# Output projection, memory queries and memory attention of an encoder layer as one pass over the token tiles

## The diff under test

The three phases become one, `token_pass`, and the same 16 tiles go through it once. Iteration n holds the output projection and the queries of tile n, the attention and the product with w_mem_o of tile n-1, and the router logits of tile n-2. All split weights (w_out, w_mem_q, w_mem_o) stay in SBUF; the raw ones arrive in buffers that are used for other things later. x1 is held for two tiles only. The queries are made with tokens on the partitions, so that the factor of the token's norm and that of the head's norm become one factor per token and head, which ScalarE applies as the scale of the exponential; norm_mem_g goes into the weight w_mem_q, and mem_q_norm_g into the keys. The queries are turned by four transposes per tile. The loops are unrolled, and most per-tile buffers are single. The five gate tiles are freed with the mixer.

The diff, cut to its core (the three old functions, shown above, are removed whole):

```diff
+        g, gk, gq, gain = p.sb("g", [P, KD]), p.sb("gk", [P, 1]), p.sb("gq", [P, 1]), p.sb("gain", [P, 1])
...
+            dve.tensor_tensor(gain[:], gk[:], gq[:], ALU.mult).then_inc(gain_ready, 1)
+            dve.wait_ge(gain_ready, 1)
...
-                dve.scalar_tensor_tensor(out=mkT[:, h], in0=raw[:, h], scalar=gk[:, 0:1], in1=inv[:, h],
+                dve.scalar_tensor_tensor(out=mkT[:, h], in0=raw[:, h], scalar=gain[:, 0:1], in1=inv[:, h],
                                          op0=ALU.mult, op1=ALU.mult).then_inc(k_ready, 1)
...
-def output_projection(nc, a, k, s, x1, rstd, w, early):
+def token_pass(nc, a, k, s, out, mkT, mv, aff, w):
...
+    LAST = TILES - 1
+    with Phase(nc, "token") as p:
+        woh, wol = (p.sb(n, [P, KM, D], F32R) for n in ("woh", "wol"))
+        wqh, wql = (p.sb(n, [P, KD, MEM_W], F32R) for n in ("wqh", "wql"))
+        wmh, wml = (p.sb(n, [P, MEM_HEADS, D], F32R) for n in ("wmh", "wml"))
+        mix, x1 = p.sb("mix", [P, D]), p.pair("x1", [P, D])
+        mh, ml = (p.sb(n, [P, KM, P], F32R) for n in ("mh", "ml"))
+        hh, hl = (p.sb(n, [P, KD, P], F32R) for n in ("hh", "hl"))
+        oh, ol = (p.sb(n, [P, MEM_HEADS, P], F32R) for n in ("oh", "ol"))
+        x2, h3 = p.sb("x2", [P, D]), p.sb("h3", [P, D])
+        h3T = p.pair("h3T", [P, KD, P])
...
+        pr = w[:, 0].rearrange("p (h m) -> p h m", h=MEM_HEADS)
+        prT = w[:, 1].rearrange("p (u n) -> p u n", u=PAIRS)
+        junk = w[:, 1]
+        qs, qT = w[:, 2, 0:HALF], w[:, 2, HALF:D]
+        g = w[:, 3]
+        w_q = w[:].rearrange("p r d -> p (r d)").rearrange("p (k n) -> p k n", k=KD)
+        staged = [x2[:], h3[:], flat(h3T[0]), flat(h3T[1])]
+        pt = p.pair_of_banks("pt")
+        acc = [p.ps(f"acc{b}", [P, 512]) for b in range(3)]
+        psc = [p.ps(f"psc{u}", [P, 2, MEM]) for u in range(PAIRS)]
+        po = p.ps("po", [P, MEM_HEADS, P])
...
+            load_mix(0)
+            for c in range(4, KM):
+                sp.dma_start(staged[c - 4], a["w_out"][0][c * P:(c + 1) * P]).then_inc(wo_in, 16)
+            sp.dma_start(g_m[:], a["norm_mem_g"][0].rearrange("(k p) -> p k", p=P)).then_inc(gm_in, 16)
+            load_x(0)
+            sp.wait_ge(mix_turned, 2)
+            load_mix(1)
+            load_x(1)
+            sp.wait_ge(wo_low, 4)
+            sp.dma_start(w_q, a["w_mem_q"][0].rearrange("(k p) n -> p k n", p=P)).then_inc(wq_in, 16)
+            sp.wait_ge(wo_low, KM)
+            for h in range(MEM_HEADS):
+                sp.dma_start(staged[h], a["w_mem_o"][0][h * P:(h + 1) * P]).then_inc(wm_in, 16)
...
+            for n in range(LAST + 2):
+                if n >= 1:
+                    sp.wait_ge(x2_ready, 2 * n)
+                    sp.dma_start(out_v[n - 1], x2[:]).then_inc(x2_out, 16)
+                    if n + 1 <= LAST:
+                        load_x(n + 1)
+                if n + 2 <= LAST:
+                    sp.wait_ge(mix_turned, 2 * (n + 2))
+                    load_mix(n + 2)
+                if n >= 1:
+                    sp.wait_ge(h3_ready, n)
+                    sp.dma_start(h3_v[n - 1], h3[:]).then_inc(h3_out, 16)
...
         @block.gpsimd
...
+            def normalise(n, u):
+                pool.wait_ge(rtot_ready, 2 * n + u + 1)
+                pool.tensor_tensor(pr[:, 2 * u:2 * u + 2], pr[:, 2 * u:2 * u + 2],
+                                   rtot[:, n, 2 * u:2 * u + 2].unsqueeze(2).broadcast_to([P, 2, MEM]), ALU.mult).then_inc(prn_ready, 1)
...
+                    pool.wait_ge(q_squared, n + 1)
+                    pool.wait_ge(eps_ready, n + 1)
+                    pool.tensor_scalar(t_q[:, n], ssq_q[:, n], eps_x[:, n:n + 1], None, ALU.add).then_inc(r_step, 1)
+                    pool.wait_ge(r_step, 2 * n + 1)
+                    pool.tensor_tensor(r_q[:, n], t_q[:, n], half4[:], ALU.pow).then_inc(r_step, 1)
...
         @block.tensor
...
+            def project_out(n, half):
+                pe.wait_ge(ml_ready, 2 * n + 2)
+                if half == 0 and n >= 2:
+                    pe.wait_ge(x2_ready, 2 * (n - 2) + 2)
+                if half == 1:
+                    pe.wait_ge(qs_ready, n)
+                for c in range(KM):
+                    if n == 0:
+                        pe.wait_ge(wo_low, c + 1)
+                    for v, (y, z) in enumerate(((mh, woh), (mh, wol), (ml, woh))):
+                        mm = pe.matmul(acc[half][:], y[:, c, :], z[:, c, at_half(half)],
+                                       start=(c == 0 and v == 0), stop=(c == KM - 1 and v == 2))
+                mm.then_inc(y_done, 1)
...
+            def turn_queries(n):
+                pe.wait_ge(qs_ready, n + 1)
+                pe.wait_ge(ol_ready, n)
+                for h in range(MEM_HEADS):
+                    mm = pe.transpose(po[:, h, :], qs[:, h * P:(h + 1) * P], k["ident"][:])
+                mm.then_inc(q_turned, 1)
+
...
+            def add_memory(n):
+                pe.wait_ge(ol_ready, n + 1)
+                for half in range(2):
+                    if half == 0 and n >= 2:
+                        pe.wait_ge(logits_taken, n - 1)
+                    if half == 1:
+                        pe.wait_ge(x1_ready, min(2 * (n + 1) + 1, 2 * TILES))
...
+            def turn_h3(n):
+                pe.wait_ge(h3_ready, n + 1)
+                pe.wait_ge(ml_ready, min(2 * (n + 2) + 2, 2 * TILES))
...
+            turn_mix(0)
+            for n in range(LAST + 3):
+                if n <= LAST:
+                    project_out(n, 0)
+                if 1 <= n <= LAST + 1:
+                    turn_weights(n - 1)
+                if n <= LAST:
+                    project_out(n, 1)
+                if 1 <= n <= LAST + 1:
+                    heads(n - 1)
+                if n <= LAST:
+                    turn_x1(n)
+                if 1 <= n <= LAST + 1:
+                    add_memory(n - 1)
+                if n + 1 <= LAST:
+                    turn_mix(n + 1)
+                if n <= LAST:
+                    queries(n)
+                if 1 <= n <= LAST + 1:
+                    turn_h3(n - 1)
+                if n <= LAST:
+                    turn_queries(n)
+                if n >= 2:
+                    logits(n - 2)
+                if n <= LAST:
+                    scores(n)
...
         @block.scalar
...
+            def take_queries(n):
+                act.wait_ge(q_done, n + 1)
+                act.wait_ge(q_turned, n)
+                act.activation(qs, acc[1][:], ACT.Copy).then_inc(qs_ready, 1)
+                act.wait_ge(qs_ready, n + 1)
+                act.wait_ge(x_squared, n + 1)
+                for h in range(MEM_HEADS):
+                    last = act.activation(junk[:, h * P:(h + 1) * P], qs[:, h * P:(h + 1) * P], ACT.Square, accum_out=ssq_q[:, n, h:h + 1])
+                last.then_inc(q_squared, 1)
...
+                        last = act.activation(pr[:, h], psc[u][:, e, :], ACT.Exp, scale=r_q[:, n, h:h + 1], bias=nb[:, n, h:h + 1],
+                                              accum_out=total[:, n, h:h + 1])
...
+            for n in range(LAST + 2):
+                if n >= 1:
+                    exps(n - 1)
+                    take_weights(n - 1)
+                    high_heads(n - 1)
+                if n <= LAST:
+                    high_x1(n)
+                    square_x1(n)
+                if n + 1 <= LAST:
+                    high_mix(n + 1)
+                if n == 0:
...
+                if n <= LAST:
+                    take_queries(n)
+                if n >= 1:
+                    take_h3(n - 1)
...
         @block.vector
...
+                for u in range(PAIRS):
+                    heads = slice(2 * u, 2 * u + 2)
+                    dve.wait_ge(scored, 2 * n + u + 1)
+                    dve.tensor_reduce(mx[:, n, heads], psc[u][:], AX_X, ALU.max).then_inc(max_ready, 1)
+                    dve.wait_ge(max_ready, 2 * n + u + 1)
+                    dve.wait_ge(r_step, 2 * n + 2)
+                    dve.scalar_tensor_tensor(out=nb[:, n, heads], in0=mx[:, n, heads], scalar=-1.0, in1=r_q[:, n, heads],
+                                             op0=ALU.mult, op1=ALU.mult).then_inc(nb_ready, 1)
+                for u in range(PAIRS):
+                    heads = slice(2 * u, 2 * u + 2)
+                    dve.wait_ge(exped, 2 * n + u + 1)
+                    dve.reciprocal(rtot[:, n, heads], total[:, n, heads]).then_inc(rtot_ready, 1)
+
+            def low_heads(n):
+                dve.wait_ge(oh_ready, n + 1)
+                dve.tensor_tensor(ol[:], po[:], oh[:].bitcast(F32), ALU.subtract).then_inc(ol_ready, 1)
+
...
+            for c in range(4):
+                low_out(c)
+            low_mix(0)
+            for c in range(4, KM):
+                low_out(c)
+            dve.wait_ge(router_in, 32)
+            for n in range(LAST + 3):
+                if 1 <= n <= LAST + 1:
+                    maxima(n - 1)
+                if n <= LAST:
+                    add_x(n, 0)
```

(249 more changed lines are left out.)

398 lines of the change are left out of this document (65 added, 333 removed).

## The program it belongs to

```python
x = x + concatenate([att_out, ml_out], -1) @ w_out            # 1024 -> 1024
h = rmsnorm(x, norm_mem_g)
q = rmsnorm((h @ w_mem_q).reshape(B, S, 4, 128), mem_q_norm_g)   # norm of each head
k, v = split(rmsnorm(mem, mem_kv_norm_g) @ w_mem_kv, 2, -1)
k = rmsnorm(k.reshape(B, 256, 4, 128), mem_k_norm_g)
p = softmax(einsum('bshd,bmhd->bhsm', q, k) * 128 ** -0.5)
x = x + einsum('bhsm,bmhd->bshd', p, v).reshape(B, S, 512) @ w_mem_o
h = rmsnorm(x, norm_ffn_g)
aff = softmax(h @ w_router + b_router)                        # 16 experts
```

## The kernel as it stood

| | us |
|---|---|
| median of 3 runs | 2848.94 |
| the profiled execution, its own time | 2850.45 |
| its span in the trace | 2848.8 |
| TensorE matmul busy in the span | 2614.1 (92%) |
| VectorE / ScalarE / GpSimd busy | 1430.9 / 1097.6 / 334.3 |

### One profiled run, no edit

The page is one execution under the profiler, slowest core; times in us unless marked ns, Lnnn a source line. Parts: engine busy times, 40 slices in busy tenths (PEclk is TensorE's granted clock), DMA queues, the critical chain, the costliest instruction groups (busy, mean ns, idle before and its releaser), DMA issues. The chain is left out here.

```text
span 2848.8 us, 46378 instructions
## 1 busy us (share of the span) xinstructions
PE 2614.1 (92%) x17205; PEld 2328.9 (82%) x17205; DVE 1430.9 (50%) x2635; ACT 1097.6 (39%) x2050; POOL 334.3 (12%) x414
## 2 busy tenths in 40 slices
PE   7999999948999879989699749999999999999997
PEld 6887799937888658877589639999999999999997
DVE  6536600045666532235555565555555555555553
ACT  6533211125565521133333214444444444444442
POOL 2000000013343200010022210000000101000100
PEclk9999999978999889999899859999999999999998
DMA  5212111166666332210022326666666666666662
GB/s 170 85 63 68 59 56 62 46 176 199 176 169 176 112 118 88 81 38 1 11 86 88 129 78 194 206 208 207 208 207 208 207 207 208 207 208 207 207 208 73
DMA packets 295172, 392.11 MB, mean 138 GB/s; under 512 B 24144, under 2 KB 236112, under 8 KB 294992
## 3 DMA queue, kind: packets, MB, share of 16 engines
q1 hardware_dynamic: 285776, 355.96, 39.0%
q0 software_dynamic: 9216, 33.56, 4.7%
HBM read 324.19 MB, written 65.27 MB: 137 GB/s over the span
## 5 line engine op out<-in xcount | busy, mean ns | idle before, releaser
L2273 PE MATMUL moe_pg<-moe_xh,moe_guh 128*128 128x256 f32 x2048 | 582.7, 285 | 7.0 <-DVE moe_xl L2361 7.0
L2273 PE MATMUL moe_pg<-moe_xh,moe_gul 128*128 128x256 f32 x2048 | 580.3, 283 | 0.0
L2273 PE MATMUL moe_pg<-moe_xl,moe_guh 128*128 128x256 f32 x2048 | 580.2, 283 | 0.0
L2273 PEld LDWEIGHTS moe_pg<-moe_xh,moe_guh 128*128 128x128 f32 x2048 | 393.3, 192 | 16.9 <-issue 12.5
L2273 PEld LDWEIGHTS moe_pg<-moe_xl,moe_guh 128*128 128x128 f32 x2048 | 393.5, 192 | 3.2
L2273 PEld LDWEIGHTS moe_pg<-moe_xh,moe_gul 128*128 128x128 f32 x2048 | 393.4, 192 | 0.0
L2350 DVE TENSOR_TENSOR moe_gul<-lists_gu,moe_guh 128x2048 fp32r<-128x2048 f32 x128 | 293.5, 2293 | 178.4 <-ACT moe_guh L2298 178.4
L2298 ACT ACTIVATE moe_guh<-lists_gu 128x2048 fp32r<-128x2048 f32 x128 | 243.2, 1900 | 57.6 <-PEq L2231 57.6
L2320 ACT ACTIVATE moe_gs<-moe_pg 128x256 f32<-128x256 f32 x128 | 49.2, 384 | 465.5 <-PE moe_pg L2273 465.4
L2260 PE MATMUL moe_py<-moe_wdh,moe_hh 128*128 128x512 f32 x512 | 205.9, 402 | 0.0
L2260 PE MATMUL moe_py<-moe_wdl,moe_hh 128*128 128x512 f32 x512 | 200.1, 391 | 0.0
(11 more groups left out here) (391 smaller groups left out, 5393.4 us busy)
## 6 DMA issues: line engine op xcount, KB each, us to landing
lists_gu<-in_w_exp_gate SPq DMA_DIRECT2D x64, 1024.0 KB, 5.2
lists_gu<-in_w_exp_up SPq DMA_DIRECT2D x64, 1024.0 KB, 7.6
lists_wd<-in_w_exp_down SPq DMA_DIRECT2D x64, 1024.0 KB, 4.9
proj_w<-in_w_in SPq DMA_DIRECT2D x11, 1024.0 KB, 6.2
scratch_wide<-proj_wide SPq DMA_DIRECT2D x64, 128.0 KB, 1.7
mix_qk<-scratch_qkT SPq DMA_DIRECT2D x16, 512.0 KB, 3.9
mix_nm<-scratch_negM SPq DMA_DIRECT2D x32, 256.0 KB, 6.0
mix_ei<-scratch_eiT SPq DMA_DIRECT2D x32, 256.0 KB, 7.0
```

Of the source, the lines that this page charges most:

```text
L2273: mm = pe.matmul(pg[f % 2][:, q, :], w[f % RING][:, q, c, :], x[b][:, c, :], start=(c == 0 and n == 0), stop=(c == KD - 1 and n == 2))
```

## On the chip

Change in run time: -0.6%.

The changed kernel takes 2829.12 us (median of 5, 2824.93 to 2836.62) against 2848.94 us before: ratio 0.994, 95% interval 0.9919 to 0.9962, 20 us faster. The forecast was 2795 us.

A forecast was written before the change was run, and what follows sets the result against it. TensorE was taken to bound the kernel: 31.9 x 16 = 510 us, plus 25 and 17, gave 552 against 606, minus 54; with something for single buffers, 2795 us was forecast, range 2772 to 2822.

The forecast's parts named there:

- The change saves TensorE work in the second phase, and most of the idle time between phases: Three phases, 1016 to 1622 us: TensorE, busy 543 of 606 us, gets less work and fewer gaps; 552 us forecast.
- 31.2 us of work and 0.7 us of wait per tile: Each of 16 tiles: TensorE work of 12.0, 12.4, 5.5 and 1.3 us, plus one exposed wait before the w_mem_o product.
- well under half: In each tile, VectorE, ScalarE and GpSimd are busy for well under half of 31.2 us, so they can hide.
- 25 us for the ramp and 17 us for the tail: Ends of the pass: 25 us for ramp and first tile, 17 us for the unhidden last tile and router.
- With something for single buffers that are not quite hidden: Whole forecast: an allowance of unstated size for single buffers not quite hidden, named on the way to 2795 us.
- The rival, a chain of scores to weights that is not hidden: In the pass, chain and single-buffered hand-offs delay TensorE 5 us a tile, 80 us, near 2870; slower by over 0.2%: 0.05.
- 552 against 606, minus 54: Last step of the sum: the pass takes 552 us where three phases took 606, so 54 us less.

## Afterwards

### Why the prediction was wrong

**Main cause.** The pass works as forecast, but gives 45 us where 54 were expected, and 28 us are lost again in the experts' loop, whose code didn't change but was moved. At each of the loop's six jumps back TensorE waits 3.05 to 4.6 us for instructions, until 1.4 to 1.7 us behind the end of a fetch in the DMA records, and then runs for a while at a lower granted clock (0.57 in the 4 us from 1788). With 204 idle semaphore increments that move the loop to another place in the instruction stream, the changed kernel takes 2800.17 us instead of 2829.12; with 256, nearly one block by the estimate from the pass, the stalls are back and it takes 2827.09. With 81 such increments in the kernel before, which has none of the stalls, they appear there and cost 27.5 us. The direction and the mechanism of the gain were right; the total was not.

**"The change saves TensorE work in the second phase, and most of the idle time between phases": right.** TensorE's busy time from 1016 us to the end of the stretch fell from 543.45 to 518.04 us, 21 of the 25 us by the change. The waits at the starts of the second and third phase, 8.7, 10.0 and 9.1 us, are gone. The idle time of the whole stretch fell by a good third only, from 62.6 to 39.0 us, since the start and the tail keep waits of their own.

**31.2 us of work and 0.7 us of wait per tile: right.** Two tiles are 31.96 us apart against 31.9 forecast, and the wait for the low part of the heads is 0.54 us. VectorE (151.99 us busy of 425) and ScalarE (132.99) hide behind TensorE. That they would be busy for "well under half" didn't follow for VectorE from the rows given, 263.28 us over 16 tiles or 16.5 of 31.2 us a tile; it came true because the change takes VectorE work out as well.

**25 us for the ramp and 17 us for the tail: 8 us short.** From 1016 us on the pass takes 557 us where 552 were forecast, but it started 4.2 us earlier, ahead of all that was changed. Counted from its first transpose it is 44.7 us shorter than the three phases, 561 us on the scale on which those take 606, and without 16 tiles of 31.96 us that leaves 50 us for ramp and tail instead of 42. In the first tile TensorE waits 8.8 us for x1: VectorE's first addition stands behind the router's weights, which were asked for last, and its second behind the 5.38 us split of w_mem_q. Both were in the diff and not in the sum. The tail has waits of 2.7, 1.4 and 4.3 us.

**"With something for single buffers that are not quite hidden": nothing was added.** 2848.94 less 54 is 2794.9, so the forecast of 2795 us holds no such term.

**The rival, a chain of scores to weights that is not hidden: it didn't occur.** No wait for it shows from 1100 to 1520 us; at the tail, where no half projection covers it, it shows with 2.7 us. (Its price was mis-added too: 2795 and 80 are 2875, not 2870, before any lower clock.)

**The step that failed is the last of the sum: "552 against 606, minus 54", taken over to the whole time.** It assumes that what comes behind the pass is moved as it is, and puts the cost of moving it at nothing. The experts, from their first to their last moe_pg<-moe_xh,moe_guh matmul, take 1132.6 us before, 1160.5 us after, and 1132.3 us after with the 204 increments. The six waits make up most of these 27.9 us: 21.8 us of standstill, and behind each the matmuls of 256 columns start 0.21 us apart instead of 0.12 for 13 to 26 of them, so that its first 40 of them, start to start, take 6.2 to 7.4 us instead of 4.9, 10.8 us in all. Together that is 32.6 us, less the 2.4 us by which the waits for moe_xl shrank (5.5 to 3.1), and less 1.9 us by which the changed kernel is shorter ahead of the first of the six (141.8 us from the first moe_pg matmul instead of 143.7); 0.4 us are over. Without the stalls the sum would have been too low by the ramp and the tail of above: with the 204 increments the kernel is 44.2 us faster than the kernel before measured beside it (2844.38), where 54 were forecast, and its 2800.17 us lie inside the range of 2772 to 2822.

The case could have been seen ahead only as a risk: the diff unrolls loops, so that every later loop of the program moves, and the time of this loop's jump depended on where it landed: in the changed kernel all six jumps have a wait for "issue" without increments and with 256, and none has one with 32 or with 204. The changed kernel and the kernel before both fetch two blocks at the jump, 3.1 to 3.5 us apart. In the kernel before the first matmul starts about when the second fetch does, in the changed kernel 1.4 to 1.7 us behind that fetch's end. That the first matmul there lies across the next border, and so waits for the second block, is the author's reading of these times and of the runs that moved the loop.

### What to carry to other kernels

Split a result by stage before explaining it: if the changed stage gained what was forecast and an untouched one lost, look at what the change moved. Idle time put to "issue" at the first instruction of a hardware loop's body, once per iteration, was instruction fetch here; a few dozen idle instructions ahead of the loop, in a place where the engine waits anyway, show whether its place is at fault, and may be the cure. Spread them thin: in the token choice, 13 increments in each of 15 search rounds cost nothing, and 17 in each cost some 5 us. Compare when a stage starts as well as when it ends, since 4 of the 49 us by which the pass ended earlier were not its own. Do this for each version anew, as the next edit moves the loop again, and treat differences under 1% between two versions with such a loop as possibly made by code position, which was worth 27 of 2829 us here.

### What the runs showed of the hardware

- A loop body of 2,212 TensorE instructions (by the trace; 8.7 blocks of about 254, an estimate) is fetched anew in each iteration, 11 blocks by the DMA records in both kernels, 10 where 32 idle instructions moved it. At the jump two are fetched, and those fetches start 3.0 to 3.6 us apart. With a border just ahead of the body's first matmul TensorE waits 2.5 to 4.6 us per jump, until 1.1 to 1.7 us behind the end of the second fetch (18 jumps in three runs); that fetch takes 0.9 to 2.3 us, and the longest waits stand where it takes longest. A border 28 instructions into the body costs 0.2 to 1.1 us. The loop moved by 32 or by 204 instructions from the bad place has no wait for "issue" from 1700 to 2800 us.
- A standstill costs more than its length. After the first one of the changed kernel (3.05 us; from 1760 to 1785 us TensorE was busy for 25.00 us at a granted clock of 1.00) 14 matmuls of 256 columns start mostly 0.21 us apart and the later ones 0.12 us; the granted clock in the 4 us from 1788 is 0.57. Behind the six standstills the first 40 of these matmuls take 6.2 to 7.4 us, start to start, and at the jumps of the kernel before 4.9.
- The author's estimate of the distance between the loop's places in the two kernels didn't hold: with 52 idle semaphore increments in the kernel before the waits stand 28 instructions into the body (0.18 to 1.12 us), with 81 ahead of its first matmul (19.5 us in all). Why 52 missed is open.
- An unrolled pass of 16 tiles, some 5,700 TensorE instructions in a straight line, showed no wait for instructions at all: from 1100 to 1520 us every wait is the 0.5 us one for the heads. The kernel before ran part of this in a loop and had none either.
